# Two gate projection steps instead of one in each gap of the recurrent core's tiles 1 to 4

### What is the reference?

```python
for l in range(2):
    h = rms_norm(x, norm_mix[l])
    proj = h @ w_in[l]
    u_pool, q, k, v, p_rw, gate_logits = split(proj)
    b_pool = pool_mixer(u_pool, pool_w[l], pool_scale[l])
    b_da = diff_attention(rope(q), rope(k), v, lam, lambda_init, da_subln[l])
    b_rw = rwkv7_mixer(p_rw, ...)        # the recurrent branch
    up = einsum('blnc,ncd->blnd', stack([b_pool, b_da, b_rw]), w_branch[l])
    gates = sigmoid(gate_logits)         # 3 x 1024 columns
    x = x + sum(gates * up, branches) @ w_out[l]
    x = x + conv_glu_ffn(rms_norm(x, norm_ffn[l]), ...)
# then the second block: a gated recurrence beside a convolution, and a mixture of 16 experts
```

### What does the change do?

In the gaps of tiles 1 to 4 the core asks for two steps of the fill instead of one. Nothing else is edited; the fill's order of work is the same, and calls that come after its end issue nothing.

```diff
@@ core_pe
         ck, cw = chunks(j)
         away = 1 if j else 0
         key = lambda name: (l, j, name)
-        beside = lambda n=1: fill(n if j else 3)
+        beside = lambda n=2: fill(n if j else 3)
```

### What did one profiled run look like?

One profiled execution on the slowest core, in us unless ns is written; L12 is line 12 of the kernel. 1 busy time (PEld: TensorE's weight loads), 2 busy tenths in 40 slices (PEclk: granted clock), 3 DMA queues, 4 the chain that ended last, 5 costly groups with the idle time before them and its releaser, 6 DMA issues.

```text
span 2750.0 us, 58101 instructions
## 1 busy us (share of the span) xinstructions
PE 2680.6 (97%) x25663; PEld 2454.4 (89%) x25663; DVE 1828.3 (66%) x2782; ACT 1134.2 (41%) x1844; POOL 354.4 (13%) x213
## 2 busy tenths in 40 slices
PE   8998999999999999999999999999999999999998
PEld 8987898999999999988899899999987788877886
DVE  7743345555888846844444455888845998888887
ACT  6332324534333323532424543433323346466664
POOL 1210122121111100210122121011100000010001
PEclk9999999999999999999999999999999999999999
DMA  4210222255333343211222154344332322499996
GB/s 148 81 43 23 82 77 76 71 189 183 116 128 133 127 137 124 80 54 36 59 87 82 57 173 145 100 138 134 134 101 94 93 92 69 161 359 391 390 393 257
DMA packets 113186, 372.28 MB, mean 135 GB/s; under 512 B 12560, under 2 KB 13728, under 8 KB 112544
## 3 DMA queue, kind: packets, MB, share of 16 engines
q1 hardware_dynamic: 88848, 304.04, 32.4%
q10 hardware_dynamic: 17568, 40.84, 4.2%
q0 software_dynamic: 6512, 23.62, 2.3%
HBM read 336.51 MB, written 31.94 MB: 134 GB/s over the span
## 4 chain that ended last, share of the span: by engine, by line
PE 83%; DVE 9%; ACT 4%; issue 2%; DMA 2%; POOL 0%; ACTq 0%; DVEq 0%; SPq 0%; POOLq 0%
PE PS L320 81%; DMA RING<-wts 1%; DVE RINGR L315 1%; DVE HR L486 1%; DVE ARENA L850 0%; ACT ARENA L412 0%; PE PS L3236 0%; PE PS L1394 0%; ACT HIGHR L304 0%; DVE ARENA L1737 0%; PE PS L920 0%; DVE ARENA L852 0%; DVE H L496 0%; DVE ARENA L1183 0%; DVE ARENA L817 0%
## 5 line engine op out<-in xcount | busy, mean ns | idle before, releaser
L320 PE MATMUL PS<-HR,HIGHR 128*128 128x264 f32 (+1 forms) x2976 | 846.0, 284 | 2.0 <-issue 2.0
L320 PEld LDWEIGHTS PS<-HR,HIGHR 128*128 128x128 f32 x2976 | 562.3, 189 | 5.4 <-issue 2.4
L320 PE MATMUL PS<-XR,HIGHR 128*128 128x264 f32 (+2 forms) x1760 | 552.9, 314 | 6.5 <-ACT STAGE L616 5.3
L320 PE MATMUL PS<-XR,RINGR 128*128 128x264 f32 (+1 forms) x1568 | 446.4, 285 | 0.0
L304 ACT CAST HIGHR<-RING 128x1024 fp32r<-128x1024 f32 (+2 forms) x340 | 330.5, 977 | 245.6 <-DMA RING<-wts 108.9
L320 PE MATMUL PS<-HH,HIGHR 128*128 128x264 f32 (+2 forms) x1472 | 424.5, 288 | 2.8 <-DVE RINGR L315 1.4
L320 PE MATMUL PS<-HH,RINGR 128*128 128x264 f32 (+2 forms) x1472 | 421.4, 286 | 0.0
L315 DVE TENSOR_TENSOR RINGR<-RING,HIGHR 128x1024 fp32r<-128x1024 f32 (+2 forms) x272 | 307.8, 1137 | 118.7 <-ACT HIGHR L304 118.4
L320 PEld LDWEIGHTS PS<-XR,HIGHR 128*128 128x128 f32 x1760 | 333.1, 189 | 31.0 <-issue 10.0
L320 PE MATMUL PS<-ARENA 64*64 64x64 f32 (+8 forms) x8666 | 303.0, 232 | 24.4 <-issue 22.0
L320 PEld LDWEIGHTS PS<-ARENA 64*64 64x64 f32 (+5 forms) x8666 | 256.8, 138 | 61.2 <-issue 28.0
(11 more groups left out here) (442 smaller groups left out, 5204.8 us busy)
## 6 DMA issues: line engine op xcount, KB each, us to landing
RING<-wts SPq DMA_DIRECT2D x324, 512.0 KB, 3.6
ARENA<-wmoe SPq DMA_DIRECT2D x204, 512.0 KB, 6.8
RING<-wts SPq DMA_DIRECT2D x52, 256.0 KB, 2.9
gates<-STAGE ACTq DMA_DIRECT2D x48, 264.0 KB, 4.2
ARENA<-gates ACTq DMA_DIRECT2D x48, 264.0 KB, 3.0
ys<-RING ACTq DMA_DIRECT2D x16, 512.0 KB, 7.0
RING<-wts SPq DMA_DIRECT2D x16, 384.0 KB, 3.0
ys<-STAGE POOLq DMA_DIRECT2D x8, 512.0 KB, 6.5
```

Of the source, the lines that this page charges most:

```text
L320: return e.matmul(out, lhsT, rhs, start=start, stop=stop, skip_group_check=True)
```

### How long did it take before?

| | before |
|---|---|
| time, median of 3 (lowest to highest) | 2748.31 us (2746.76 to 2751.6) |
| span of the profiled execution | 2750.0 us |
| TensorE matmul busy | 2680.6 us, 97% |
| VectorE busy | 1828.3 us, 66% |
| ScalarE busy | 1134.2 us, 41% |
| GpSimd busy | 354.4 us, 13% |
| chain that ended last, TensorE's share | 83% |

### What happened to the run time?

New time over old: 1.0086, so slower.

The change makes the kernel slower: 2774.06 us (median of 4 runs, 2765.5 to 2775.99) against a median of 2747.53 us before (4 runs). The measured ratio is 1.0086, with a 95% interval of 1.0069 to 1.0104; the quotient of the two medians is 1.0097.

A forecast was written before the change was run, and what follows sets the result against it. TensorE was taken to bound the kernel nearly everywhere, so only idle time removed or opened counts: 2748 - 18 won in the core + 25 lost at the attention's end, about 2755 us, range 2736 to 2770.

The forecast's parts named there:

- the loss: End of the attention: about 12 us of new idle per layer, 25 us in two layers.
- The chain at the end: From the copy of the last attention result through exponentials, eight casts and last subtraction: about 23 us before the merge.
- ScalarE's chain: End of the attention, from the copy at 518.2 to the last exponential at 535.5: 17 us, much of it remaining.
- the cover: Fill steps left behind the last attention unit: 13 instead of 53, at roughly 0.8 us each about 10 us.
- the 12 us of the estimate: Before the merge: new TensorE idle per layer, from a chain of about 23 us against about 10 us of steps.
- What was won in the core: Both layers' cores: some 16 us of idle won, perhaps 18 with the lower clock after long stalls.
- waits without a producer ("issue"): Layer 0's core: 15.2 us lost to supply of small 64x64 matmuls; large ones between them give about 60% back.
- six stretches of 3.3 and 2.5 us of idle: Idle per 25 us stretch in layers 0 and 1, over six stretches each: about 16 and 10 us.
- The way to the other side: Issue stalls nearly all removed, end chain 16 us: 26 us won, 12 lost, 2734 us; faster by over 0.2%: 0.26.

### Why was the prediction wrong?

The forecast was 2755 us, at most 2770; measured were 2774 us. Its direction was right: time won in the core, more time lost at the end of the attention. The term that was mis-sized is the loss: forecast were 25 us in two layers, measured about 41 us.

**The main cause: the fill, the stream of gate and pool steps, ran out where it was needed.** Thirteen steps instead of 53 were left behind the last attention unit. The moved steps cost 29 us a layer where nothing gains from them (measured by issuing them in a block behind an unchanged core, which made the kernel 1.66% slower). The end of the attention became 14.9 us shorter (48.4 to 33.5 us) and the attention's units 6.4 us longer (185.1 to 191.5 us), so 8.5 us came back. That leaves about 20.4 us lost per layer, 41 us in two.

- *The chain at the end, put at 23 us, measured 28.3 us* (from the copy of the last result to the last subtraction, 537.8 to 566.1 us). The forecast let ScalarE's chain keep its 17 us up to the last exponential while the cover shrank; it took 22.6 us. The last steps of the stream now fall into it: ScalarE evacuates two tanh between the exponentials where it was one, with a table load of 1.28 us on either side of each, and TensorE in turn waits 1.7 us for a pool copy, 4.1 us for a tanh and then 9.7 us for the last subtraction. That is 15.5 us of idle per layer against the 12 us of the estimate. The cover was mis-stated too, by terms that nearly cancel: the thirteen steps, put at 10 us, kept TensorE busy for about 9 us, four of them being short pool outputs, and some 4 us of column sums, which the forecast left out, covered as well.
- *The attention's units were not in the sum at all.* The forecast counted steps as if they were alike, 0.8 us each. One step of a pool output is two matmuls in the trace, where a gate step is six, and two such steps now filled a gap in which VectorE first had 3.2 us of window sums to do. TensorE waited 4.3 us there, once per layer.
- *The clock was not in the sum of the loss either.* In windows of 1 us in layer 0 the granted clock is 0.50 from 513 to 518 us and from 557 to 570 us; that is the lower of its two levels (1.2 GHz of 2.4 GHz). The first fall came within the wait of 4.3 us, the second just behind the wait of 4.1 us, in which TensorE had stood still since 551.8 us. TensorE works again from 514.8 and from 566.3 us on, so about 4 us of work in each place ran at half speed. This is part of the 20.4 us.

**What was won in the core: 18 us forecast, about 14 us measured, and otherwise split.** Layer 0 won 29.2 - 13.4 = 15.8 us, as the forecast's reading of the waits without a producer ("issue") as a shortage of instructions, and not of data, had it: these waits fell from 15.2 to 4.1 us. Layer 1 won nothing: core and follow-up grew by 30.0 us for steps worth 28.6 us. It had 8.8 us of such waits to win, of which the forecast counted on 60%, and after the change it had 10.1 us of them. The loss lies in its last tile: tiles 1 to 3 grew by 18.3 us for 33 steps worth 24 us, tile 4 by 13.1 us for 11 steps worth 8 us. There TensorE stood still for 4.0 us, and the clock was at 0.50 for 6.8 us from the midst of that wait on. With the extra steps in layer 0 alone the kernel took 2754.2 us and layer 1 kept its old stages, so this is layer 1's own doing. The split is uncertain by some 6 us: an unchanged core of layer 0 took 6.0 us less in the kernel with the block than before, and one of layer 1 3.5 us more. The forecast's working has a slip as well: six stretches of 3.3 and 2.5 us of idle are 20 and 15 us, where it wrote 16 and 10; the trace has 18.2 and 11.7 us in the core and what follows.

**The sum with the measured terms:** 41 - 14 = 27 us, against 24.0 us between the two spans; the other stages of the second trace are 2 us shorter, and the rest is rounding.

**The way to the other side**, 2734 us, needed the chain at the end to shrink to 16 us; it grew to 28.3 us.

Half the added steps (tiles 1 and 2 only) took 2750.3 us, 0.14% more than before (0.00 to 0.27%). There 29 steps were left, at most 21 us against a chain of 28 us; the wait before the merge was 5.0 us instead of 9.7 us, while in layer 0 the time of the core and what follows rose by only 0.6 us for 24 more steps. This fits a loss that grows as the work left behind the attention falls short of the chain.

**What stays open:** why the stalls of layer 1 survived the whole change. They did not survive everything: with two steps in tiles 1 and 2 only, layer 1's core had 5.6 us of them, and with the matmuls of each step doubled instead of new steps, the same number of matmuls per gap, it had 3.5 us, and its tiles 1 to 4 took 9.2 us less than with the change (155.3 against 164.5 us). The doubled matmuls lack the transfers of the additional gates, but also their evacuation and their splits, and the code behind was shifted. The longest stall ended behind an instruction block whose transfer began only when a burst of data transfers was over (last section); that points to the transfers, but transfers alone were not taken away.

### What carries over to other kernels?

Work that fills gaps is a fixed stock: before moving some of it, compare what is left at the place it is taken from with the chain that it hid there, and walk the stream to see which steps now fall into which gap, since short steps, and steps that load another engine ahead of its critical work, cover little. A chain that ran under cover does not keep its length once the cover's own evacuations fall into it. A stall without a producer is worth filling only as far as it goes: in layer 0 half the added steps had already recovered as much as all of them.

### What did the runs show of the hardware?

Runs of small matmuls stall with no producer: before the change "issue" held TensorE for 15.2 us in layer 0's core and 8.8 us in layer 1's. The larger of the two instruction queues moved 3.34 MB in 204 packets, 16 KB each; spread over TensorE's 25663 matmuls and as many weight loads that is 65 bytes an instruction, so one packet is about 126 matmuls with their weights (an estimate from these counts). In the core such packets start a median of 4.3 us apart, while a run of 128 of the 64x64 products took 2.31 us. All 93 waits of over 0.15 us called "issue" in the six traces lie in the two layers' cores, and each of them ends 1.2 to 1.6 us after a packet of this queue has landed. This ties the stalls to the supply of instructions; that larger matmuls relieve it is shown by the doubled matmuls, with 4.7 us of such waits instead of 24.0 us. The Trainium skill's page "Runtime: NRT & Kernel Launch", section "Instruction fetch mechanics", says that instructions are fetched in blocks of 16 KiB and that the cost is mostly hidden; the packet size agrees, and hidden it was not among 64x64 products.

With larger matmuls in between, the stalls that remain mostly follow a burst of transfers: of the six over 0.9 us after the change, five end behind an instruction packet that began within 0.1 us of a data packet's end or while data packets were still moving. The longest, in layer 1 (timeline of TensorE; then windows, whose last columns are clock, DMA share and GB/s):

```profile
1347.34 2.31 PE L320 MATMUL PS<-ARENA 64*64 64x64 f32 x128 [0.27 <-issue]
1353.66 1.12 PE L320 MATMUL PS<-ARENA 64*64 64x64 f32 x16 [4.00 <-issue]
1354.71 0.58 PE L320 MATMUL PS<-XR,HIGHR 128*128 128x258 f32 x1
1355.09 0.42 PE L320 MATMUL PS<-HR,HIGHR 128*128 128x258 f32 x1
```

```profile
1348.00:1350.00 2.00, 1.65 (x99) 1.51 (x89) 1.75 (x2) 0.59 (x1) 0.00 (x0) 1.00 0.68 207
1350.00:1352.00 2.00, 0.00 (x0) 0.00 (x0) 0.02 (x1) 0.00 (x0) 0.00 (x0) 0.94 0.52 199
1352.00:1354.00 2.00, 0.34 (x6) 0.34 (x8) 0.00 (x0) 0.00 (x0) 0.00 (x0) 0.50 0.00 0
1354.00:1356.00 2.00, 2.00 (x22) 1.88 (x19) 0.00 (x0) 1.18 (x2) 0.00 (x0) 0.50 0.00 0
```

TensorE stands still from 1349.7 us on in the middle of a run of identical products. About 200 GB/s of weights and gate stores run during the first part of this wait and nothing in the rest: the last data packet ends at 1351.27 us, the next instruction packet starts at 1351.28 us, 7.0 us after the one before it, and lands at 1352.19 us, and TensorE goes on at 1353.66 us. That the burst held the packet up is inferred from this order; no run took the burst away. Afterwards TensorE's matmuls last 0.42 us where they last 0.28 us at full clock.
